# The down product of an MLP turned and taken by Strassen quads, as the up product is

## The chip, the cores and the metric

One core of one Trainium2 chip. The time is the device's, in microseconds, of one execution; the median of three runs is given with the lowest and the highest.

## The reference

One step of a decoder layer (width 1024) over T = 576 rows: a prompt of 512 and eight samples of 8. A mixing part (RWKV-7, FoX, MoBA and stick-breaking heads) comes first; the change doesn't touch it. Then comes the MLP, with D_FF = 4096:

```
x = x + mix @ w_out
h2 = rms_norm(x, mlp_norm)
x = x + square(relu(h2 @ w_mlp_up)) @ w_mlp_down
```

Everything is float32.

## The kernel before

Engines: PE is TensorE, DVE VectorE, ACT ScalarE, POOL GpSimd, SP the queue that issues the loads.

**Products of three parts.** A float32 product is made of three fast ones. Each operand is split in a high part (ACT copies it to type fp32r) and a low part (DVE: raw minus high). `mm3` (lines 905 to 907) issues high x high, high x low, low x high. The raw weights lie in `Wraw`, two buffers of 1 MB, the parts in `WH` and `WL`.

**Quarters.** The MLP runs in four quarters r of D_FF, each an up product (1024 columns of u, channels on the partitions, tokens moving) and a down product. Quarter 0's up product is plain: eight row blocks f of 128 channels, `up_part` and the loop behind it. In quarters 1 to 3 it is four quads (`quad(i)`), each one Strassen step over two row blocks, two halves of the depth and two halves of 288 tokens: seven products in place of eight. A product is four k-steps of `mm3`, 12 matmuls of 288 columns; a quad has 84. They are called P0 to P6 here.

**A quad's weights.** Seven sums of four raw blocks stand in pairs, `form(·, n)`: pair 0 for P0 and P1, 1 for P2 and P3, 2 for P4 and P5, and one form (called pair 3) for P6. POOL makes the sums (four of 128 x 512, lines 873 to 878) once `form_lo(i-1, 3)` is done (`s_lo`), ACT takes high parts (`form_hi`, lines 1943 and 1945), DVE low parts (`form_lo`, 2769 and 2771). The sum for pair 3 goes into its own place, `S4`. The sums of h2 that the mixed products need are made once, in quarter 0 (`turn_forms`, twelve DVE operations of 128 x 1152, with ACT's copies).

**A quad's results.** `copy_p1` (ACT) takes P0's result; `partial_sums` (DVE) makes U2, then U3, then the last quarter B from it; P5 waits for U3, since its bank is used on; `crossed_sums` makes the two crossed quarters when P6 has ended. ACT applies relu and square (`square_u`) and rounds, DVE subtracts (`square_low`, line 2728, two of 128 x 576 for a quad).

**Down.** `down(r)`: tokens standing (128 of them as weights, from U), the weights w_down moving in 512 columns, 2 x 2 parts of four k-steps for each of four token tiles; the 64 sample rows go as plain float32 products (line 1552). DVE adds each bank to x2 (`take_down`), which holds x with the tokens on the partitions. The last additions are stored as y.

**Order.** Each engine's instructions are in an order written out by hand and executed in it; semaphores hold them. In the quad loop DVE has `crossed_sums(i-1)`, `form_lo(i, 3)`, `quad_low(i-1)`, `partial_sums(i)`, then `form_lo(i+1, 0..2)`; ACT has `form_hi(i, 3)`, `relu_crossed(i-1)`, a square, `copy_p1(i)`, a square, `form_hi(i+1, 0..1)`, `relu_last`, `relu_first`, `form_hi(i+1, 2)`.

## Time and profile before

| | |
|---|---|
| median of three runs | 970.32 us (966.54 to 973.47) |
| the profiled execution | 968.15 us, its span 966.4 |
| PE busy | 924.6 us (96%) |
| DVE busy | 540.9 us (56%) |
| ACT busy | 414.0 us (43%) |
| POOL busy | 100.9 us (10%) |
| chain that ended last | PE 83%, DVE 9%, ACT 3%, DMA 2% |
| PE's granted clock, mean | 0.989 of full speed |

The span runs from the first to the last instruction of one profiled execution. A matmul's busy time is longer than its distance to the next one, as matmuls overlap in the array: distances are read from start to start. The chain is followed back from the last instruction, at each step to what released it.

### The profile page before, as it was taken

To read this page: it belongs to the slowest core of one execution; us is meant where nothing else is said; L and a number is where in the kernel's file an instruction comes from. 1 tells how busy PE (TensorE), PEld (TensorE's weight loads), DVE (VectorE), ACT (ScalarE), POOL (GpSimd) and SP (SyncE) were. 2 spreads that over 40 slices of the span, in tenths; PEclk is the share of its full clock that TensorE was granted. 3 is DMA by queue.
4 is the path that set the end of the run, shared out by engine and by line. 5 is a ranking of instruction groups with operands and counts; after the bars stand their busy time and mean duration, and the time that the engine had idled before them with its cause. 6 is when DMAs were issued, how large, how long until landed. Compare 5 with 4: busy or idle time off the path is not lost.

```text
span 966.4 us, 21298 instructions
## 1 busy us (share of the span) xinstructions
PE 924.6 (96%) x8806; PEld 784.0 (81%) x8806; DVE 540.9 (56%) x930; ACT 414.0 (43%) x701; POOL 100.9 (10%) x109
## 2 busy tenths in 40 slices
PE   4999999999999889899999999999999999999998
PEld 3999999999887667675656799978987898789976
DVE  6544576647757843855544754653863386338631
ACT  5235426312242566775355425521751176117610
POOL 0000001114300000000000000003500350026000
PEclk8999999999999999899999999999999999999999
DMA  8222213311202397468995322122322232213212
GB/s 260 67 66 68 66 66 103 104 51 51 81 5 78 128 354 235 143 209 279 349 382 202 137 88 88 44 87 65 110 88 87 55 121 88 87 50 122 93 44 98
DMA packets 63850, 118.33 MB, mean 122 GB/s; under 512 B 5182, under 2 KB 33438, under 8 KB 63754
## 3 DMA queue, kind: packets, MB, share of 16 engines
q1 hardware_dynamic: 60938, 111.68, 34.4%
q0 software_dynamic: 2816, 5.29, 1.7%
q8 instruction: 70, 1.15, 0.5%
q14 instruction: 26, 0.21, 0.1%
HBM read 110.41 MB, written 6.54 MB: 121 GB/s over the span
## 4 chain that ended last, share of the span: by engine, by line
PE 83%; DVE 9%; ACT 3%; DMA 2%; issue 1%; SPq 0%; DVEq 0%; ACTq 0%
PE PS L905 17%; PE PS L906 16%; PE PS L907 16%; PE PS L1066 7%; PE PS L1228 3%; PE PS L1552 3%; PE PS L1298 2%; DVE U L2728 2%; PE PS L1250 2%; PE PS L933 2%; PE PS L1215 2%; PE PS L1334 1%; PE PS L1189 1%; PE PS L1206 1%; PE PS L1436 1%
## 5 line engine op out<-in xcount | busy, mean ns | idle before, releaser
L905 PE MATMUL PS<-WH,U 128*128 128x512 f32 x256 | 101.3, 396 | 0.0
L906 PE MATMUL PS<-WL,U 128*128 128x512 f32 x256 | 99.8, 390 | 0.0
L907 PE MATMUL PS<-WH,U 128*128 128x512 f32 x256 | 99.6, 389 | 0.0
L905 PE MATMUL PS<-WR,HR 128*128 128x384 f32 (+1 forms) x192 | 66.5, 346 | 0.0
L1066 PE MATMUL PS<-AR 64*64 64x64 f32 x1912 | 61.6, 219 | 3.5 <-issue 1.3
L906 PE MATMUL PS<-WR,HR 128*128 128x384 f32 (+1 forms) x192 | 64.6, 336 | 0.0
L2658 DVE TENSOR_TENSOR VQ<-VQ,PS 128x512 f32<-128x512 f32 x40 | 27.4, 687 | 65.9 <-PE PS L907 65.8
L1066 PEld LDWEIGHTS PS<-AR 64*64 64x64 f32 x1912 | 58.6, 135 | 6.8 <-issue 3.9
L1896 ACT ACTIVATE WH<-Wraw 128x2048 fp32r<-128x2048 f32 x18 | 34.3, 1908 | 69.0 <-PE PS L907 68.9
L2675 DVE TENSOR_TENSOR WL<-Wraw,WH 128x2048 fp32r<-128x2048 f32 x18 | 41.3, 2293 | 36.7 <-ACT WH L1896 36.7
L905 PE MATMUL PS<-h2H,WH 128*128 128x288 f32 x208 | 61.4, 295 | 0.0
L906 PE MATMUL PS<-h2L,WH 128*128 128x288 f32 x208 | 61.2, 294 | 0.0
L907 PE MATMUL PS<-h2H,WL 128*128 128x288 f32 x208 | 61.2, 294 | 0.0
L1228 PE MATMUL PS<-cst,AR 128*128 128x128 f32 x384 | 53.5, 284 | 7.8 <-ACT W L1789 5.0
L2728 DVE TENSOR_TENSOR U<-VQ,U 128x576 fp32r<-128x576 f32 x32 | 36.4, 1152 | 43.8 <-ACT U L1931 43.8
L1945 ACT ACTIVATE WH<-Wraw 128x1024 fp32r<-128x1024 f32 x24 | 25.4, 1058 | 82.8 <-PE PS L907 71.5
L905 PEld LDWEIGHTS PS<-WH,U 128*128 128x128 f32 x256 | 48.0, 188 | 15.4 <-issue 5.8
L1228 PEld LDWEIGHTS PS<-cst,AR 128*128 128x128 f32 x384 | 42.4, 143 | 20.8 <-issue 10.3
L905 PE MATMUL PS<-TF,WH 128*128 128x288 f32 x192 | 57.4, 299 | 0.7
L906 PE MATMUL PS<-TF,WH 128*128 128x288 f32 x192 | 56.7, 295 | 0.0
L907 PE MATMUL PS<-TF,WL 128*128 128x288 f32 x192 | 56.5, 294 | 0.0
L907 PEld LDWEIGHTS PS<-WH,U 128*128 128x128 f32 x256 | 48.1, 188 | 10.1
(397 smaller groups left out, 2215.0 us busy)
## 6 DMA issues: line engine op xcount, KB each, us to landing
AR<-in_cache_kv SPq DMA_DIRECT2D x120, 384.0 KB, 4.8
Wraw<-in_w_mlp_down SPq DMA_DIRECT2D x16, 1024.0 KB, 5.1
Wraw<-in_w_mlp_up SPq DMA_DIRECT2D x14, 1024.0 KB, 5.4
W<-in_w_in SPq DMA_DIRECT2D x6, 1536.0 KB, 6.5
QK<-in_cache_kv SPq DMA_DIRECT2D x8, 384.0 KB, 6.3
AR<-in_x_prompt SPq DMA_DIRECT2D x4, 512.0 KB, 5.9
Wraw<-in_w_out SPq DMA_DIRECT2D x2, 1024.0 KB, 6.8
VQ<-in_x_prompt SPq DMA_DIRECT2D x4, 512.0 KB, 5.4
```

The costliest lines, as they stand in the source:

```text
L905: mm(out, lH, rH, start=start, stop=False, skip_group_check=skip)
L906: mm(out, lH, rL, start=False, stop=False, skip_group_check=skip)
L907: return mm(out, lL, rH, start=False, stop=stop, skip_group_check=skip)
L933: last = mm(PS[rows, bank:bank + c1 - c0], hs[k // 6][:, k % 6, :], piece_raw(i)[:, k, c0:c1], start=(k == 0), stop=(k == KT - 1), skip_gr ...
L1066: last = mm(PS[h, base + c * CH:base + (c + 1) * CH], chunked(A)[h, a, c, :], B(h, a, c) if callable(B) else chunked(B)[h, a, c, :], start ...
L1228: last = turn(PS[:, (m % 2) * 512 + bb * 128:(m % 2) * 512 + (bb + 1) * 128], page_home("K", s)[:, bb, (m % 6) * 128:(m % 6 + 1) * 128], i ...
L1552: last = mm(PS[rows, bank * 512:bank * 512 + 256], us[:, kt, :], mlp_place(Wraw, q)[:, k, h * 256:(h + 1) * 256], start=(kt == 0), stop=(k ...
L1896: f(mlp_place(WH, q), mlp_place(Wraw, q), ACT.Copy).then_inc(w_hi, 1)
L1945: ins = f(form_pair(WH, p), raw_pair(i, p), ACT.Copy)
L2658: return tt(x, x, PS[:, bank * 512:(bank + 1) * 512], ADD)
L2675: tt(mlp_place(WL, q), mlp_place(Wraw, q), mlp_place(WH, q).bitcast(F32), SUB).then_inc(w_lo, 1)
L2728: tt(u_low(f), u, u_high(f).bitcast(F32), SUB).then_inc(u_lo, 1)
```

## The change

The down product is turned: y is made with its channels on the partitions (`yT`, 8 x 576, over the place of x2), the weights w_down standing and u moving, and each quarter of it is four quads of the same form as the up quads. With quarters 1 to 3 of up that makes 28 quads (`NQ`), in the order D0, U1, D1, U2, D2, U3, D3, four each; only quarter 0's up product stays plain.

- u's four sums for the mixed products of down are made by DVE (`sum_u`, 288 columns each, three links), their high parts by ACT (`high_sums`, 128 x 1152), their low parts by DVE (`low_sums`). The plain blocks get high parts (`high`) and low parts (`low_ends`, `low_crossed`). `square_u`, the sample rows' own square and `square_low` go, and so do the plain sample products.
- Every quad has POOL's four sums. The fourth now goes into the raw block itself, so it waits for `form_lo(i, 2)`, which reads that block.
- Down quads of quarters 1 to 3 add to yT: one more DVE addition of 288, one of 2 x 288 with both inputs in SBUF, and `first_sum`; those of quarter 0 write it.
- The first down quad of a quarter needs all four pairs of u: PE does three k-steps of P0 to P3, then the fourth of each when the last pair is ready.
- x2 is stored to HBM after the last residual addition, ahead of ACT's first relu of u, and loaded back near the end. The end turns yT back by 40 transposes on PE (24 inside the last quad), adds and stores.
- `turn_forms` stands in one piece in DVE's order, after pair 1 of quarter 0.
- The raw weights come by two loads of 512 KB each in place of one of 1 MB.

```diff
+            Vf = early.enter_context(nc.sbuf_tensor("Vf", [128, 32, 288], F32))
+        VF = sb("VF", [128, 32, 288], F32R)
         with ExitStack() as early:
             Tf = early.enter_context(nc.sbuf_tensor("Tf", [128, 8, 1152], F32))
         TF = sb("TF", [128, 8, 1152], F32R)
...
-
-        crossed = X6[:, 0:2 * 864].rearrange("p (r t) -> p r t", r=2)[:, :, 0:288]
+        yT = VQ[:, 0:8 * T].rearrange("p (d t) -> p d t", d=8)
+        relu = VQ[:, 8 * T:10 * T].rearrange("p (r t) -> p r t", r=2)
+        crossed = VQ[:, 8 * T + 288:8 * T + 864].rearrange("p (r t) -> p r t", r=2)
...
+        def quad_kind(i):
+
+            r, x = divmod(i + 4, 8)
+            return ("up" if x < 4 else "down"), r, x % 4
...
+                if q == 3:
+                    sp.wait_ge(resid_ev, 10)
+                    for i, (t0, nr) in enumerate(TILES):
+                        sp.dma_start(x2_home[t0:t0 + nr, :], x2[0:nr, i, :]).then_inc(y_stored, 16)
+                elif q == NM - 2:
+                    sp.wait_ge(y_stored, 16 * 5)
+                    sp.wait_ge(g_ps, 7 * (NQ - 4))
+                    for i, (t0, nr) in enumerate(TILES):
+                        sp.dma_start(x2b[0:nr, i, :], x2_home[t0:t0 + nr, :]).then_inc(in_resid, 16)
...
                 pool.wait_ge(s_sum, N_T + 4 * i + 3)
-                tt(S4.rearrange("p (k c) -> p k c", k=4), raw_block(q, 0, 1), s2, SUB).then_inc(s_sum, 1)
+                pool.wait_ge(s_lo, N_T + 4 * i + 3)
+                tt(raw_block(q, 0, 1), raw_block(q, 0, 1), s2, SUB).then_inc(s_sum, 1)
...
                 def plain(jj, a):
-                    return h2_block(h2H, jj, a), h2_block(h2L, jj, a)
+                    if kind == "up":
+                        return lambda k: (h2_block(h2H, jj, a)[:, k, :], h2_block(h2L, jj, a)[:, k, :])
+                    which = {(0, 0): B11, (1, 0): B21, (1, 1): B22}[jj, a]
+                    return lambda k: (u_block(k, which, 0), u_block(k, which, 1))
 
                 def mixed(n):
-                    return t_block(TF, n - 1), t_block(TF, n + 3)
+                    if kind == "up":
+                        return lambda k: (t_block(TF, n - 1)[:, k, :], t_block(TF, n + 3)[:, k, :])
+                    return lambda k: (VF[:, 8 * k + n - 1, :], VF[:, 8 * k + 4 + n - 1, :])
 
...
+                first = ((0, plain(0, 0), 0), (1, mixed(3), 3), (2, mixed(2), 1), (3, mixed(1), 2))
+                if kind == "down" and j == 0:
+                    pe.wait_ge(u_dve, 3 * (4 * r + 3))
+                    pe.wait_ge(v_split, 5 + 4 * r + 3)
+                    for n, moving, bank in first:
+                        if n == 2:
+                            forms(1)
+                        product(n, moving, bank, True, range(3))
+                    pe.wait_ge(u_dve, 3 * (4 * r + 3) + 2)
+                    for n, moving, bank in first:
+                        if n == 1:
+                            pe.wait_ge(v_split, 5 + 4 * r + 4)
+                        product(n, moving, bank, False, (3,))
+                    pe.wait_ge(u_dve, 3 * (4 * r + 4))
+                else:
+                    for n, moving, bank in first:
+                        if n == 2:
+                            forms(1)
+                        product(n, moving, bank, True)
                 forms(2)
-                pe.wait_ge(x_copied, 2 * i + 1)
-                product(4, plain(1, 0), X, False)
+                pe.wait_ge(x_copied, copied(i) + 1)
+                if i == NQ - 1:
+                    pe.wait_ge(c_sum, 4 * i)
+                    turn_out(0, range(6))
+                    turn_out(1, range(6))
+                product(4, plain(1, 0), 0, False)
                 pe.wait_ge(c_sum, 4 * i + 2)
-                product(5, mixed(4), Y, False)
+                product(5, mixed(4), 3, False)
+                if i == NQ - 1:
+                    turn_out(2, range(6))
+                    turn_out(3, range(6))
                 forms(3)
                 pe.wait_ge(c_sum, 4 * i + 3)
-                product(6, plain(1, 1), B, False)
...
+            def turn_out(t, ks):
+
+                t0, nr = TILES[t]
+                if t in (2, 3) and 0 in ks:
+                    pe.wait_ge(resid_ev, 10 + t - 1)
+                elif t == 4:
+                    pe.wait_ge(resid_ev, 13)
+                for k in ks:
+                    last = turn(PS[0:nr, y_at(t, k):y_at(t, k) + 128], yT[:, k, t0:t0 + nr], ident)
+                last.then_inc(turned, 1)
+
+            for i in range(NQ):
+                quad(i)
+            pe.wait_ge(c_sum, 4 * NQ)
+            turn_out(4, range(8))
+            for t in range(4):
+                turn_out(t, range(6, 8))
...
+            def high(n, which):
+
+                src = (relu[:, 0, 0:288], relu[:, 1, 0:288], relu[:, 1, 288:T])[which]
+                f(u_block(n % 4, which, 0), src, ACT.Copy).then_inc(u_hi, 1)
+
+            def high_sums(n):
+
+                act.wait_ge(u_dve, 3 * n + 1)
+                f(u_sums(VF, n % 4, 0), u_sums(Vf, n % 4, 1), ACT.Copy).then_inc(u_hi, 1)
...
+            def last_quarter(i):
+
+                c22 = relu[:, 1, 288:T]
                 act.wait_ge(c_sum, 4 * i + 3)
-                link(f(relu[:, 0, 288:T], relu[:, 0, 288:T], ACT.Relu))
+                link(f(c22, c22, ACT.Relu))
+                link(f(c22, c22, ACT.Square))
+                high(pair_no(i), B22)
+
+            def first_quarter(i):
+
+                kind, r, j = quad_kind(i)
                 act.wait_ge(g_ps, 7 * i + 5)
...
+                if kind == "down":
+                    f(yT[:, 2 * j, 0:288], bank288(i, 0), ACT.Copy).then_inc(x_copied, 1)
+                    return
+                c11 = relu[:, 0, 0:288]
+                act.wait_ge(u_dve, 3 * pair_no(i))
+                f(c11, bank288(i, 0), ACT.Relu).then_inc(x_copied, 1)
+                act.wait_ge(x_copied, copied(i + 1))
+                link(f(c11, c11, ACT.Square))
+                high(pair_no(i), B11)
+
+            def crossed_quarters(i):
 
                 act.wait_ge(c_sum, 4 * i + 4)
                 link(f(crossed, crossed, ACT.Relu))
...
+                f(crossed, crossed, ACT.Square).then_inc(u_act, 1)
+                act.wait_ge(u_act, squared(pair_no(i)))
+                high(pair_no(i), B21)
+
+            act.wait_ge(y_stored, 16 * 5)
...
+                if p and n % 2 == 0:
+                    act.wait_ge(u_dve, 3 * p)
+                r = relu[:, n % 2, :]
+                f(halves(r), pair(n % 4), ACT.Relu).then_inc(u_act, 1)
+                act.wait_ge(u_act, relu_at(n))
+                if n % 2 == 0:
+                    link(f(r, r, ACT.Square))
+                    if p == 2:
+                        act.wait_ge(s_sum, 1)
+                    high(p, B11)
+                else:
+                    f(r, r, ACT.Square).then_inc(u_act, 1)
+                    act.wait_ge(u_act, squared(p))
+                    high(p, B22)
+                    high(p, B21)
+                    if n < 4:
+                        split_hi(p + 2)
+                    if n == 5:
+                        form_hi(0, 0)
+                        form_hi(0, 1)
+                    high_sums(p)
+                if n == 3:
+                    for x in range(4):
+                        act.wait_ge(s_sum, x + 1)
+                        f(t_block(TF, x), t_block(Tf, (6, 5, 6, 7)[x]), ACT.Copy).then_inc(s_hi, 1)
+            form_hi(0, 2)
+            for i in range(NQ):
+                kind, r, j = quad_kind(i)
+                was_up = i > 0 and quad_kind(i - 1)[0] == "up"
+                if was_up:
+                    crossed_quarters(i - 1)
+                copy_p1(i)
+                if was_up and kind == "down":
+                    high_sums(pair_no(i - 1))
+                form_hi(i, 3)
+                if was_up and kind == "up":
+                    high_sums(pair_no(i - 1))
+                if i < NQ - 1:
                     form_hi(i + 1, 0)
                     form_hi(i + 1, 1)
+                if kind == "up":
+                    last_quarter(i)
+                if kind == "up" or r == 0:
+                    first_quarter(i)
+                if i < NQ - 1:
+                    form_hi(i + 1, 2)
...
+            def sum_u(n):
+
+                r0a, r0b, r1a, r1b = (relu[:, r, c:c + 288] for r in range(2) for c in (0, 288))
+                t1, t2, t3, t4 = (Vf[:, 8 * (n % 4) + 4 + x, :] for x in range(4))
+                dve.wait_ge(u_act, squared(n))
+                link(tt(t1, r0b, r0a, SUB))
+                link(tt(t2, r1b, t1, SUB))
+                link(tt(t3, r1b, r0b, SUB))
+                tt(t4, r1a, t2, SUB).then_inc(u_dve, 1)
+
+            def low(n, which):
+
+                src = (relu[:, 0, 0:288], relu[:, 1, 0:288], relu[:, 1, 288:T])[which]
+                return tt(u_block(n % 4, which, 1), src, u_block(n % 4, which, 0).bitcast(F32), SUB)
+
+            def low_ends(n):
+
+                dve.wait_ge(u_hi, 4 * n + 2)
+                link(low(n, B11))
+                low(n, B22).then_inc(u_dve, 1)
+
+            def low_crossed(n):
+
+                dve.wait_ge(u_hi, 4 * n + 3)
+                low(n, B21).then_inc(u_dve, 1)
+
+            def low_sums(n):
+
+                dve.wait_ge(u_hi, 4 * n + 4)
+                p = n % 4
+                tt(u_sums(VF, p, 1), u_sums(Vf, p, 1), u_sums(VF, p, 0).bitcast(F32), SUB).then_inc(v_split, 1)
+
...
+                dst = relu[:, 1, 288:T] if kind == "up" else yT[:, 2 * j + 1, 288:T]
+                if kind == "up":
+                    dve.wait_ge(u_hi, 4 * pair_no(i))
+                elif r:
+                    link(tt(dst, dst, U3, ADD))
                 dve.wait_ge(g_ps, 7 * i + 4)
-                dve.wait_ge(u_hi, 8 * r + 2 * j)
-                tt(relu[:, 0, 288:T], B, U3, ADD).then_inc(c_sum, 1)
+                tt(dst, bank288(i, 2), U3 if kind == "up" or not r else dst, ADD).then_inc(c_sum, 1)
+                if kind == "down" and r:
+                    both = yT[:, 2 * j:2 * j + 2, :].rearrange("p d t -> p (d t)")[:, 288:864].rearrange("p (r t) -> p r t", r=2)
+                    link(tt(both, both, U2.unsqueeze(1).to_broadcast([128, 2, 288]), ADD))
+
+            def first_sum(i):
+
+                kind, r, j = quad_kind(i)
+                y = yT[:, 2 * j, 0:288]
+                dve.wait_ge(g_ps, 7 * i + 5)
+                link(tt(y, y, bank288(i, 0), ADD))
 
...
+            for p in range(4):
+                sum_u(p)
+                low_ends(p)
+                low_crossed(p)
+                if p < 2:
+                    split_lo(p + 2)
+                if p == 2:
+                    form_lo(0, 0)
+                    form_lo(0, 1)
+                low_sums(p)
+                if p == 1:
+                    for n in range(1, 5):
+                        turn_forms(n)
+            form_lo(0, 2)
+            for i in range(NQ):
+                kind, r, j = quad_kind(i)
+                if i:
+                    crossed_sums(i - 1)
+                was_up = i > 0 and quad_kind(i - 1)[0] == "up"
+                if i > 1 and quad_kind(i - 2)[0] == "up" and was_up:
+                    low_sums(pair_no(i - 2))
+                if was_up and kind == "down":
+                    sum_u(pair_no(i - 1))
+                    low_ends(pair_no(i - 1))
+                    low_sums(pair_no(i - 1))
+                    low_crossed(pair_no(i - 1))
+                form_lo(i, 3)
+                if was_up and kind == "up":
+                    sum_u(pair_no(i - 1))
+                    low_ends(pair_no(i - 1))
+                    low_crossed(pair_no(i - 1))
+                partial_sums(i)
+                if i == NQ - 1:
+                    take_out(0, 0, range(6))
+                    take_out(1, 1, range(6))
+                if kind == "down" and r:
+                    first_sum(i)
+                if i < NQ - 1:
+                    for p in range(3):
+                        form_lo(i + 1, p)
+            take_out(2, 2, range(6))
+            take_out(3, 3, range(6))
+            crossed_sums(NQ - 1)
+            take_out(4, 4, range(8))
+            for t in range(4):
+                take_out(5 + t, t, range(6, 8))
 
 
 # ---- launch: arrays laid out for the program, one launch, outputs laid out for the reference ----
```

## Rows read from the trace of the kernel before

**Rows 1.** The page's part 1: busy time, share of the span and instructions.

```profile
PE 924.6 (96%) x8806; PEld 784.0 (81%) x8806; DVE 540.9 (56%) x930; ACT 414.0 (43%) x701; POOL 100.9 (10%) x109
```

**Rows 2.** The chain of waits, 560 to 966: start us, us, what.

```profile
572.72 0.87 PE PS L1412 x8
...
618.51 1.88 PE PS L1552 x16
...
685.20 1.66 DVE U L2728
686.88 1.86 DVE U L2728
...
715.81 1.88 PE PS L1552 x16
```

**Rows 3.** Groups by form, 540 to 966: names, shapes, count | busy us, mean ns | idle before.

```profile
L905 PE MATMUL PS<-WH,U 128*128 128x512 f32 x256 | 101.3, 396 | 0.0
...
L905 PE MATMUL PS<-h2H,WH 128*128 128x288 f32 x208 | 61.4, 295 | 0.0
...
L1552 PE MATMUL PS<-Wraw,us 128*64 128x256 f32 x256 | 31.2, 385 | 0.0
...
L2732 DVE TENSOR_TENSOR Tf<-h2H,h2L 128x1152 f32<-128x1152 f32 x4 | 5.4, 1356 | 0.1
...
L2788 DVE TENSOR_TENSOR VQ<-PS,rc 128x288 f32<-128x288 f32 x12 | 5.5, 457 | 2.2 <-PE PS L907 1.9
...
L1958 ACT ACTIVATE VQ<-VQ 128x288 f32<-128x288 f32 x12 | 5.2, 435 | 5.1 <-DVE VQ L2788 5.1
...
L1992 ACT ACTIVATE TF<-Tf 128x1152 fp32r<-128x1152 f32 x4 | 4.7, 1170 | 15.8 <-DVE Tf L2735 15.8
```

**Rows 4.** Timeline of PE, 668 to 708: start us, us, instruction.

```profile
670.27 0.29 PE L905 MATMUL PS<-h2H,WH 128*128 128x288 f32 x1
...
681.42 0.30 PE L905 MATMUL PS<-h2H,WH 128*128 128x288 f32 x1
...
689.66 0.40 PE L905 MATMUL PS<-TF,WH 128*128 128x288 f32 x1
```

**Rows 5.** Timeline of DVE, 681 to 711.

```profile
681.12 1.23 DVE L2771 TENSOR_TENSOR WL<-Wraw,WH 128x1024 fp32r<-128x1024 f32 x1 [0.35 <-ACT WH L1945]
682.26 0.75 DVE L2794 TENSOR_TENSOR VQ<-PS,rc 128x576 f32<-128x576 f32 x1
682.93 0.68 DVE L2769 TENSOR_TENSOR WL<-us,WH 128x512 fp32r<-128x512 f32 x1
...
709.86 0.76 DVE L2728 TENSOR_TENSOR U<-VQ,U 128x576 fp32r<-128x576 f32 x1 [0.83 <-ACT U L1931]
```

**Rows 6.** Timeline of ACT, 681 to 708.

```profile
681.62 0.63 ACT L1943 ACTIVATE WH<-us 128x512 fp32r<-128x512 f32 x1 [0.54 <-PE PS L907]
683.04 0.69 ACT L1968 ACTIVATE VQ<-VQ 128x576 f32<-128x576 f32 x1 [0.79 <-DVE VQ L2794]
```

**Rows 7.** Timeline of POOL, 681 to 708.

```profile
685.06 1.29 POOL L875 TENSOR_TENSOR Wraw<-Wraw 128x512 f32<-128x512 f32 x1
686.31 1.81 POOL L876 TENSOR_TENSOR rc<-rc,Wraw 128x512 f32<-128x512 f32 x1
688.20 1.69 POOL L878 TENSOR_TENSOR us<-Wraw,rc 128x512 f32<-128x512 f32 x1
```

**Rows 8.** Timeline of ACT, 562 to 600.

```profile
583.19 0.65 ACT L1982 ACTIVATE VQ<-PS 128x576 f32<-128x576 f32 x1 [7.18 <-PE PS L1439]
```

**Rows 9.** PE near the start: its timeline, and a window (PE busy first, granted clock third from last).

```profile
20.37 0.61 PE L905 MATMUL PS<-HR,WR 128*128 128x288 f32 x1 [3.58 <-DVE rcL L2075]
...
24.82 0.29 PE L905 MATMUL PS<-HR,WR 128*128 128x288 f32 x1
...
20.00:22.00 2.00, 1.63 (x7) 1.63 (x8) 1.97 (x4) 0.00 (x0) 0.00 (x0) 0.50 0.77 278
```

**Rows 10.** Timeline of the last stretch, 962 to 967.

```profile
962.58 0.42 DVE L2660 TENSOR_TENSOR VQ<-VQ,PS 64x256 f32<-64x256 f32 x1
```

More of the change, by code:

```diff
@@ L551, in pair_free, with relu_at, squared, copied @@
         def pair_free(i, p):
-            r, j = i // 4 + 1, i % 4
-            return pair_used(i - 1, p) if j else mlp_used(8 * r - 2 + p // 2)
+            return pair_used(i - 1, p) if i else (u_ps, 6 + p // 2 * 2)
+        def relu_at(f):
+            return f + f // 2 + 1
+        def squared(n):
+            return 3 * n + 3 if n < 4 else 9 + n
+        def copied(i):
+            return sum(2 - (quad_kind(x)[0] == "down" and quad_kind(x)[1] > 0) for x in range(i))
         def form(ring, n):
@@ L1431, in up_part @@
                 t = slice(a * 288, (a + 1) * 288)
-                out = pair(f)[:, a, :]
+                out = pair(f % 4)[:, a, :]
                 pe.wait_ge(w_hi, q + 1)
@@ L1470, in quad, with product @@
             def quad(i):
-                r, j = i // 4 + 1, i % 4
-                X, Z, Y, B = (quad_bank(i, n) for n in range(4))
-                def product(n, moving, bank, start):
+                kind, r, j = quad_kind(i)
+                def product(n, moving, bank, start, ks=range(4)):
                     wH, wL = form(WH, n), form(WL, n)
-                    for k in range(4):
-                        last = mm3(PS[:, bank * 512:bank * 512 + 288], (wH[:, k, :], wL[:, k, :]),
-                                   (moving[0][:, k, :], moving[1][:, k, :]), start and k == 0, k == 3, skip=not start)
-                    last.then_inc(g_ps, 1)
+                    out = bank288(i, bank)
+                    for k in ks:
+                        last = mm3(out, (wH[:, k, :], wL[:, k, :]), moving(k), start and k == 0, k == 3, skip=not start or len(ks) < 4)
+                    if 3 in ks:
+                        last.then_inc(g_ps, 1)
@@ L1562, in _, with y_at @@
-            down(0)
-            for r in range(1, NR):
-                for j in range(4):
-                    quad(4 * (r - 1) + j)
-                down(r)
+                product(6, plain(1, 1), 2, False)
+            def y_at(t, k):
+                if t == 4 or k < 6:
+                    return (t % 2 * 2 if t < 4 else 0) * 512 + k * 128
+                return (4 + t) * 512 + (k - 6) * 128
+            def turn_out(t, ks):
[4 more added lines that the diff above has]
+                    pe.wait_ge(resid_ev, 13)
+                for k in ks:
+                    last = turn(PS[0:nr, y_at(t, k):y_at(t, k) + 128], yT[:, k, t0:t0 + nr], ident)
+                last.then_inc(turned, 1)
@@ new lines, in crossed_sums @@
+                b = quad_bank(i, 2)
+                src = PS[:, b * 512:(b + 2) * 512].rearrange("p (r t) -> p r t", r=2)[:, :, 0:288]
+                dst, more = crossed, U2.unsqueeze(1).to_broadcast([128, 2, 288])
+                if kind == "down":
+                    dst = yT[:, 2 * j:2 * j + 2, :].rearrange("p d t -> p (d t)")[:, 288:864].rearrange("p (r t) -> p r t", r=2)
+                    if r:
+                        more = dst
+                tt(dst, src, more, ADD).then_inc(c_sum, 1)
@@ new lines, in _ @@
+            form_lo(0, 2)
+            for i in range(NQ):
+                kind, r, j = quad_kind(i)
+                if i:
+                    crossed_sums(i - 1)
[21 more added lines that the diff above has]
+                        form_lo(i + 1, p)
```

360 lines of the change are left out of this document (95 added, 265 removed).

## Prediction

> **What bounds the kernel now.** I read the page's engine line first: PE works 96% of the span [rows 1]. The chain that ended last, cut to the MLP, says where: blocks of products with nothing between them, and only in the up quads two short stretches in which DVE and not PE is followed [rows 2]. So the MLP is bound by PE, with DVE close behind.
>
> The first product of a down block stands at 618.51 and 715.81 [rows 2]: one quarter is 97.3 us. Its quads begin at 670.27 [rows 4], so down is 51.8 us and the four up quads are 45.5. A quad is 84 matmuls of 288 columns; the first takes 11.15 us (670.27 to 681.42, [rows 4]), 0.133 us each, a product of 12 of them 1.6 us. The next quad loses 0.3 us: its sixth product (call the seven P0 to P6) starts at 689.66, with a gap in front of it [rows 4].
>
> That small loss is the thing to read. DVE's orders before P5's partial sums are two subtractions of the squares, and these took 1.66 and 1.86 us [rows 2]; the same instruction takes 0.76 at 709.86, when POOL is still [rows 5]. POOL's second, third and fourth sum stand at 685.06, 686.31 and 688.20 [rows 7]. The first subtraction starts at 685.20, inside POOL's second sum, and ends 0.51 after that sum has ended (686.35). POOL's third, due at 686.31, then takes 1.81 and not 1.29: it ends 1.26 after the subtraction. The second subtraction ends 0.62 after that one. They take turns, each held for the other's whole instruction. U2 and U3 (one input in PSUM) take their usual 0.46 during the fourth sum.
>
> The Trainium skill (SBUF — State Buffer, Who interferes with whom) says it as a rule: a DVE instruction with two SBUF inputs against a GpSimd instruction that reads SBUF is an exclusive lock, and with one such input there is no contest. If it were shared bandwidth instead (1.77/0.76 = 2.3 times slower), sum_u would take 4.3 us rather than the 5 worked out below, some 0.7 less per quad.
>
> **What the change removes.** The down products in 512 columns (three kinds of 256) and the 256 of the sample rows [rows 3]: 51.8 us per quarter. Instead four quads of 84 matmuls: 4 x 11.15 = 44.6. PE gains 7.2 per quarter, 28.8 us in all. Seven products for eight is only part of that: 288-column matmuls pay 0.133 where 9/16 of 512's 0.229 would be 0.129.
>
> **What it adds to an up quad.** Per pair of row blocks: four sums of 288 columns (sum_u, chained), three low parts of 288 and one of 1152 on DVE. Nearest rows: 0.46 for 288 (from PSUM, same size), 1.36 for 1152 [rows 3]; in a row, 0.49 when linked, else 0.37. It takes away two of 0.76. I now walk one up quad that follows an up quad, t = 0 at the end of form_lo(i, 2), in each engine's own order:
> - crossed_sums ends 0.66 (as 682.35 to 683.01 in [rows 5]). POOL's fourth sum now waits for form_lo(i, 2), so it runs to 1.37 and low_sums behind it to 2.65.
> - ACT: relu and square of the crossed quarters 0.7 each, high part 0.43, copy_p1 0.4, form_hi(i, 3) 0.63 [rows 3, 6]: done at 3.4. form_lo(i, 3) 0.68 [rows 5]: 4.13. This releases POOL's next three sums.
> - sum_u starts 4.05, so exactly against POOL. Its first sum gets in first (4.5); then one POOL sum (1.2) and one DVE sum (0.3) in turn: 9.05. Without the lock: 5.98.
> - low_ends and low_crossed: 10.27. U2, U3: 11.12. P5 may start at 11.2 and the quad ends two products later, 14.4. B's sum: 11.60.
> - ACT: high_sums 1.17 to 10.26, form_hi(i+1, 0) and (1) 1.06 each to 12.2, last_quarter and first_quarter (six of 0.43) to 14.74, form_hi(i+1, 2) to 15.7; form_lo(i+1, 2) 1.22: 16.98, where the loop closes.
>
> So the loop is 17.0 us where PE needs 11.15. The bound from the other side, with no turn lost to POOL, is the same walk with 5.98: 14.0. Even a perfect order can't be below the locked work: DVE with two SBUF inputs 3.4 (three forms) + 0.6 + 1.9 + 1.3 + 1.3 = 8.5, POOL 4 x 1.3, together 13.7. (Before: 5.4 + 5.2 = 10.6, just under 11.15.) The SP queue isn't late: a raw block is asked for at form_lo(i-1, 3), a whole loop before POOL needs it. I take 17.0, since the order puts sum_u right behind what starts POOL. The first up quad of a quarter has no sum_u: 11.2. The second begins with form_lo late (3.55 after its P0): 14.4 + 3.55 = 17.95. Up: 11.2 + 17.95 + 17 + 17 = 63.1 against 45.5.
>
> **First down quad of a quarter.** PE now waits for low_sums of the third pair, 5.0 after the quad before it ended; 36 matmuls (4.8) to 9.9, then 3 of P0. Only then can ACT do copy_p1, high_sums (1.17) and DVE low_sums (1.36): 13.4. Nine more matmuls 14.6, three products 19.4; the next form_lo(·, 0) is 0.5 late behind POOL: 19.95. The other three hold 11.15: their locked work is 4.0 + 0.5 + 0.7 + 5.2 = 10.4. Down: 53.4. **A quarter: 116.5 against 97.3, +19.2, three times +57.7.**
>
> **First quarter.** Up to the end of the up products PE is unchanged; the copy of x2 to HBM and ACT's wait for it fit before 583.19, ACT's first relu [rows 8], 16 us after the last residual is summed. DVE is then booked out: sums and lows of two pairs, two splits (2.2 each), and twelve turn_forms operations of 1.36 in a row, from 601.3 to 618.8. ACT's copies stand between them, so pair 2 is relu'd at 617.4, not 608.9. POOL's first sums fall into it too. low_sums(2) ends at 628.5, and there D0 starts, 10 late. Inside it 1.3 for P5 and 0.9 at its end: 642.0; three more quads: 675.5 against 670.3. **+5.2.** The bound on the other side is -7.2, if DVE kept up.
>
> **Tail.** 24 transposes (0.109 each, [rows 2]) inside the last quad, 2.6. After its last product: crossed sum 1.2, 8 transposes 1.1, an addition of 1024 columns 1.2, four of 256 at 0.42: 5.2 against two additions of 0.42 before, the last to 963.0 [rows 10]. The store behind is alike. **+6.9.**
>
> **Sum.** 5.2 + 57.7 + 6.9 = +69.8. Then the clock: after 3.58 us without work PE's granted clock is 0.50 (1.2 GHz), where 288 columns last 0.24 [rows 9]. Gaps of 3 to 5 us come back in every late quad. At half speed 24 matmuls take 2.6 more, but in an up quad that mostly runs inside the loop of DVE and ACT (0.2). In the first down quads and D0 PE is on the path: 4 x 2.6 at most; I take half, with the rest +6. So +76: span 966.4 to 1042, the profiled time 968.15 to 1044. The median of the runs is 970.3, 2 above it: 1046.
>
> **Rivals.**
> - The loop without POOL's turns (14.0): up quads 3 less each, 9 of them, 27 less: 1019. For it: POOL's start might slip past sum_u. Against: both hang on form_lo(i, 3). 0.17.
> - PE stays the bound, the gain arrives: 970.3 - 28.8 + 6.9 = 948, faster. One mechanism: the new DVE work lies beside the products. It decides the sign where all late quads and D0's start together lose less than 28.8 - 6.9 = 21.9. The nine late up quads alone lose 9 x 2.55 = 23 by the locked work of 13.7, which speaks against it. 0.07.
> - The clock costs in full: every gap makes the whole next stretch run at 1.2 GHz, 5 us in each of 12 late quads and 10 in D0: 1046 + 64 = 1110 at worst, 1080 half of it. In the trace PE was back at 2.4 GHz before 24.82, 4.5 us into its matmuls (0.29 again, [rows 9]), so I give it 0.14. The Trainium skill (TensorE: Matmul & The Clock Gate, Part 1) speaks for it: idle PE falls to 1.2 GHz and must earn 2.4 back.
> - The forecast, +60 to +90: 0.57. A mixture between rivals, +10 to +45 or near nothing: 0.05.
>
> **How the numbers follow.** The time is the forecast's. The range, 1000 to 1080, takes in the first rival and half of the third's cost. A measurement of this kernel (966.5 to 973.5 in three runs) tells about 1%. Faster: 0.07; same: 0.04; slower: 0.89.
>
> **What would show it.** In up quads after up quads, P5 idle some 5 us until DVE's U3, start to start 16 to 18 us, the t sums of sum_u 1.3 to 1.6 us each from the second on; first down quads 19 to 23 with the longest waits on low_sums; other down quads 11.2 without gaps; DVE and ACT in the chain in place of PE; D0's start at 628. It would be wrong if sum_u's instructions took 0.46 throughout, or P5 never waited.

## The result and the profile after

| | before | after |
|---|---|---|
| median of the runs, us | 971.05 (966.54 to 973.47, 4 runs) | 1048.84 (1045.52 to 1052.62, 4 runs) |
| profiled span, us | 966.4 | 1044.3 |
| mean granted clock | 0.989 | 0.953 |

The changed kernel is slower: ratio 1.081, 95% interval 1.075 to 1.087. The first rows of the page after (busy time, then PE's share of each fortieth and its granted clock):

```profile
PE 927.2 (89%) x9166; PEld 830.7 (80%) x9166; DVE 678.4 (65%) x1135; ACT 465.0 (45%) x781; POOL 186.5 (18%) x173
...
PE   4999999999998998989999969977699678978696
...
PE 67%; DVE 17%; ACT 7%; issue 3%; POOL 2%; DMA 2%; SPq 0%; ACTq 0%; DVEq 0%; POOLq 0%
```

PE's busy time hardly moved (924.6 in [rows 1]): fewer columns, but some of them at half speed. What moved is DVE, 137.5 us more, and POOL, 85.6 more. The chain that ended last now follows DVE for 17% of the span and ACT for 7%, and PE's digits have dips, one group in each of three quarters. What ended PE's waits, in order of size (us in total, times, longest us):

```profile
PE PS L916 <- DVE rc L2819: 40.8, 9, 6.1
PE PS L916 <- DVE VF L2808: 28.6, 7, 10.3
```

L2819 is U3, the sum that P5 waits for, and its nine waits are the nine late up quads. L2808 is low_sums: once at D0 (10.34) and twice in each first down quad. One late up quad on DVE (start us, us, instruction):

```profile
705.00 0.75 DVE L2850 TENSOR_TENSOR VQ<-PS,rc 128x576 f32<-128x576 f32 x1
705.66 2.08 DVE L2808 TENSOR_TENSOR VF<-Vf,VF 128x1152 fp32r<-128x1152 f32 x1
...
708.52 0.69 DVE L2773 TENSOR_TENSOR WL<-Wraw,WH 128x512 fp32r<-128x512 f32 x1 [0.78 <-ACT WH L1935]
709.12 0.45 DVE L2783 TENSOR_TENSOR Vf<-VQ 128x288 f32<-128x288 f32 x1
709.61 1.43 DVE L2784 TENSOR_TENSOR Vf<-VQ,Vf 128x288 f32<-128x288 f32 x1
711.08 1.43 DVE L2785 TENSOR_TENSOR Vf<-VQ 128x288 f32<-128x288 f32 x1
712.54 1.40 DVE L2786 TENSOR_TENSOR Vf<-VQ,Vf 128x288 f32<-128x288 f32 x1
...
715.58 0.46 DVE L2819 TENSOR_TENSOR rc<-PS,rc 128x288 f32<-128x288 f32 x1
...
721.69 0.75 DVE L2850 TENSOR_TENSOR VQ<-PS,rc 128x576 f32<-128x576 f32 x1
```

From one crossed_sums (L2850) to the next is the loop, 16.69 us. sum_u is four instructions of one size: the first gets in ahead of POOL (0.45), the other three take 1.4 each. U3, of the same 288 columns but with one input in PSUM, takes 0.46. POOL is still by then; in the kernel before, U3 took as long inside POOL's fourth sum (688.20 to 689.89, [rows 7]):

```profile
689.15 0.46 DVE L2784 TENSOR_TENSOR rc<-PS,rc 128x288 f32<-128x288 f32 x1
```

PE in a late up quad and in the first down quad of that quarter, after the change:

```profile
716.09 0.40 PE L916 MATMUL PS<-TF,WH 128*128 128x288 f32 x1 [3.74 <-DVE rc L2819]
...
741.25 0.58 PE L916 MATMUL PS<-usR,WH 128*128 128x288 f32 x1 [3.50 <-DVE VF L2808]
...
752.28 0.40 PE L916 MATMUL PS<-VF,WH 128*128 128x288 f32 x1 [2.94 <-DVE VF L2808]
...
759.00 0.37 PE L916 MATMUL PS<-usR,WH 128*128 128x288 f32 x1 [0.50 <-ACT WH L1937]
```

And the same stretches as windows (us, then busy time of PE, PEld, DVE, ACT, POOL, granted clock third from last):

```profile
705.66:722.36 16.70, 12.96 (x86) 12.73 (x85) 13.96 (x17) 9.05 (x15) 5.57 (x5) 0.90 0.19 63
741.25:752.28 11.03, 8.08 (x40) 7.85 (x40) 3.84 (x8) 1.98 (x3) 0.00 (x0) 0.73 0.00 0
759.00:770.20 11.20, 11.20 (x85) 11.20 (x85) 9.28 (x12) 4.26 (x6) 5.75 (x4) 1.00 0.29 95
```

The last is an ordinary down quad: PE without a gap, at full clock, 11.2 us.

**The sum, in the profiled execution.** The first up quad starts at 674.70 (670.27 in [rows 4]): +4.4. The three quarters from there take 117.75, 118.44 and 118.7 (the last without its 24 transposes), 354.9 against 3 x 97.3 = 291.9: +63.0. The rest is the tail, +10.5. Together +77.9, the difference of the spans.

### The profile page after: what moved, and what is told of

The parts are those of the page before. It is cut to its first block, busy times and chain, and to the rows that moved or that the text cites. A ratio compares the mean times of both kernels' runs of the same rounds, so it can differ in the third digit from the quotient of the medians.

```text
span 1044.3 us, 22590 instructions
## 1 busy us (share of the span) xinstructions
PE 927.2 (89%) x9166; PEld 830.7 (80%) x9166; DVE 678.4 (65%) x1135; ACT 465.0 (45%) x781; POOL 186.5 (18%) x173
## 4 chain that ended last, share of the span: by engine, by line
PE 67%; DVE 17%; ACT 7%; issue 3%; POOL 2%; DMA 2%; SPq 0%; ACTq 0%; DVEq 0%; POOLq 0%
PE PS L916 13%; PE PS L918 13%; PE PS L917 13%; PE PS L1077 7%; PE PS L1239 3%; PE PS L1309 2%; ACT WH L1937 2%; PE PS L1261 2%; PE PS L944 2%; PE PS L1226 1%; DVE Vf L2784 1%; DVE WL L2775 1%; DVE Vf L2785 1%; DVE Vf L2786 1%; PE PS L1345 1%
## 5 line engine op out<-in xcount | busy, mean ns | idle before, releaser
L916 PE MATMUL PS<-TF,WH 128*128 128x288 f32 x192 | 61.2, 319 | 40.8 <-DVE rc L2819 40.8
L2775 DVE TENSOR_TENSOR WL<-Wraw,WH 128x1024 fp32r<-128x1024 f32 x56 | 71.7, 1280 | 35.3 <-ACT WH L1937 35.2
L1937 ACT ACTIVATE WH<-Wraw 128x1024 fp32r<-128x1024 f32 x56 | 58.8, 1051 | 68.5 <-POOL Wraw L885 61.0
L916 PE MATMUL PS<-VF,WH 128*128 128x288 f32 x256 | 78.3, 306 | 8.8 <-DVE VF L2808 8.8
L883 POOL TENSOR_TENSOR rc<-Wraw 128x512 f32<-128x512 f32 x28 | 38.6, 1379 | 226.9 <-DVE Tf L2739 140.4
L918 PE MATMUL PS<-VF,WL 128*128 128x288 f32 x256 | 77.7, 303 | 0.0
L917 PE MATMUL PS<-VF,WH 128*128 128x288 f32 x256 | 77.6, 303 | 0.0
L916 PEld LDWEIGHTS PS<-TF,WH 128*128 128x128 f32 x192 | 38.9, 202 | 42.8 <-DVE rc L2819 42.8
L889 POOL TENSOR_TENSOR Wraw<-Wraw,rc 128x512 f32<-128x512 f32 x28 | 36.2, 1292 | 162.9 <-DVE WL L2775 162.9
L917 PE MATMUL PS<-TF,WH 128*128 128x288 f32 x192 | 60.1, 313 | 0.0
L916 PEld LDWEIGHTS PS<-VF,WH 128*128 128x128 f32 x256 | 50.6, 198 | 9.6 <-DVE VF L2808 9.5
L1791 ACT ACTIVATE W<-PS 128x512 f32<-128x512 f32 x72 | 40.3, 593 | 32.7 <-PE PS L1239 32.7
```

The source lines that it names most:

```text
L883: tt(s1, raw_block(q, 1, 0), raw_block(q, 1, 1), ADD).then_inc(s_sum, 1)
L889: tt(raw_block(q, 0, 1), raw_block(q, 0, 1), s2, SUB).then_inc(s_sum, 1)
L916: mm(out, lH, rH, start=start, stop=False, skip_group_check=skip)
L917: mm(out, lH, rL, start=False, stop=False, skip_group_check=skip)
L918: return mm(out, lL, rH, start=False, stop=stop, skip_group_check=skip)
L1791: f(KTr[m % 4], PS[:, (m % 2) * 512:(m % 2 + 1) * 512], ACT.Copy).then_inc(kt_ev, 1)
```

## The experiments

The span is a poor measure between them: the MLP's start moves from execution to execution (the last scaling of rows on DVE starts at 567.4 to 573.7). So besides the time I give "the rest", from that instruction to the span's end, in the one profiled execution of each kernel: 397.6 before, 476.9 after. The loop of a late up quad is the distance of two crossed_sums. Each set had its own runs of the kernel before, with medians of 967.3, 970.5 and 970.2. A single run has no interval; there the trace decides. Diffs are cut to their core.

**a1_pool8: is it POOL?** POOL's four sums shrink from 512 to 8 columns (the weight sums, so the products' numbers, are left out). The edit, for each of the four:

```diff
-                tt(s1, raw_block(q, 1, 0), raw_block(q, 1, 1), ADD).then_inc(s_sum, 1)
+                b = lambda x, y: raw_block(q, x, y)[:, :, 0:2]
+                c1, c2 = s1[:, :, 0:2], s2[:, :, 0:2]
+                tt(c1, b(1, 0), b(1, 1), ADD).then_inc(s_sum, 1)
```

> POOL's four sums are cut from 512 to 8 columns, so most of the sums of weights are missing; all waits stay. Theory (turns between DVE and POOL, and the loop from form_lo(i, 2) to form_lo(i+1, 2)): the second to fourth sum of sum_u take 0.46 us instead of 1.43, the loop of an up quad after an up quad falls from 16.7 to 14.0, nine times 2.7; the first down quads lose 2 less each; in all about -32: 1017. Rival (the turns cost nothing on the path, the order alone does): the loop stays above 16 and the total within 5 us of 1049. Rival (DVE's work hides without POOL): up quads at 11.2, total about 985 or less.

Measured: 1014.07 us, ratio 1.049 (1.046 to 1.052); rest 441.9, 35.0 less. Loop 13.87, sum_u 0.45, 0.46, 0.51, 0.46:

```profile
821.26 0.75 DVE L2852 TENSOR_TENSOR VQ<-PS,rc 128x576 f32<-128x576 f32 x1
...
825.88 0.46 DVE L2786 TENSOR_TENSOR Vf<-VQ,Vf 128x288 f32<-128x288 f32 x1
...
835.13 0.75 DVE L2852 TENSOR_TENSOR VQ<-PS,rc 128x576 f32<-128x576 f32 x1
```

So POOL's sums, by holding DVE and by standing in the loop, are 35 of the 79 us. With no POOL at all to speak of, the kernel is still 5% slower than before. One part of the expectation missed: the first down quads are not 2 us shorter but take 17.3 to 18.4 (17.4 to 17.8 after the change). The gain is in the up quads, 10.5 to 11.7 us per quarter.

**a2_sum8: turns or shared bandwidth?** From the second quarter on sum_u, high_sums and low_sums work on 8 columns (the operands' sums are left out); POOL keeps its 512.

```diff
+                if n >= 4:
+                    r0a, r0b, r1a, r1b, t1, t2, t3, t4 = (z[:, 0:8] for z in (r0a, r0b, r1a, r1b, t1, t2, t3, t4))
```

> From quarter 1 on sum_u, high_sums and low_sums work on 8 of 288 columns (most of u's sums are stale); POOL is untouched. Exclusive turns: the short sums still wait for a whole POOL sum each, so the second to fourth still take about 1.2 us though their own work is some 0.15; the loop falls only by 1.0 to 15.7; first down quads lose about 3 less: total about 1030. Rival (shared bandwidth): they take 0.2 to 0.4 us, the loop falls to about 14.2 and the total to about 1015.

Measured: 1021.12 us (one run); rest 449.7, 27.2 less. Loop 15.3 to 15.55. DVE's four and POOL's two beside them:

```profile
835.77 0.16 DVE L2786 TENSOR_TENSOR Vf<-VQ 128x8 f32<-128x8 f32 x1
835.96 1.28 DVE L2787 TENSOR_TENSOR Vf<-VQ,Vf 128x8 f32<-128x8 f32 x1
837.27 0.17 DVE L2788 TENSOR_TENSOR Vf<-VQ 128x8 f32<-128x8 f32 x1
837.47 1.15 DVE L2789 TENSOR_TENSOR Vf<-VQ,Vf 128x8 f32<-128x8 f32 x1
```

```profile
835.93 1.29 POOL L883 TENSOR_TENSOR rc<-Wraw 128x512 f32<-128x512 f32 x1 [2.76 <-DVE WL L2774]
837.29 1.30 POOL L885 TENSOR_TENSOR Wraw<-Wraw 128x512 f32<-128x512 f32 x1
```

An instruction with 0.16 us of work takes 1.28, to within 0.02 of the end of POOL's sum: it is held for the whole of the other, not slowed in proportion. That is the rule which the prediction took from the Trainium skill (SBUF — State Buffer, Who interferes with whom), and it decides against shared bandwidth. The gain was larger than expected: the third short sum got in 0.02 before POOL's next (837.27, 837.29), so two of three turns were paid, and the first down quad's middle wait fell from 2.94 to 0.84.

**a3_pool_late: can POOL wait?** POOL starts its sums only when DVE is done with the pair's lows.

```diff
+                if i and quad_kind(i - 1)[0] == "up" and i > 1 and quad_kind(i - 2)[0] == "up":
+                    pool.wait_ge(u_dve, 3 * (pair_no(i - 2) + 1))
```

> POOL starts its sums of a quad behind an up quad pair only when sum_u and the low parts of the pair are done. The turns are gone (sums at 0.46) and P5 waits less, but form_hi(i+1, 0) and (i+1, 1) now wait for POOL. Theory (a loop through all four engines): the loop stays at 17 us, the wait moves from P5 to the next quad's P0; total 1045 to 1055. Rival (the turns themselves are the cost): loop 14, total about 1020.

Measured: 1054.05 us (one run); rest 480.8, 3.9 more. Loop 17.15. All of sum_u takes 0.46, and nothing is won: in one loop P5 waits 3.27, P0 0.97 for an operand that comes from POOL's sums, and P4 1.05 for ACT's copy_p1, which is late in its turn. The line that shows it (ACT idle for POOL's late sum):

```profile
839.92 1.06 ACT L1939 ACTIVATE WH<-Wraw 128x1024 fp32r<-128x1024 f32 x1 [2.95 <-POOL Wraw L887]
```

The turns taken by themselves are not the cause. The loop is a chain form_lo, POOL's sums, form_hi, form_lo through three engines. In the changed kernel sum_u ends together with POOL's third sum (713.94 and 713.63), and ACT goes on from there; put one behind the other, as here, POOL's sums end the wait.

**b1_sumfirst, b2_sumfirst_act: the order of the late up quads.** b1 puts sum_u and the lows ahead of form_lo(i, 3), which starts POOL; b2 adds ACT's last and first quarter ahead of form_hi(i+1, 0).

```diff
-                form_lo(i, 3)
                 if was_up and kind == "up":
                     sum_u(pair_no(i - 1))
                     ...
+                form_lo(i, 3)
```

```diff
+                early = was_up and kind == "up"
+                if early:
+                    last_quarter(i)
+                    first_quarter(i)
                 if i < NQ - 1:
                     form_hi(i + 1, 0)
```

> In up quads behind up quads DVE makes sum_u and the low parts before form_lo(i, 3) instead of behind it: sum_u runs where POOL is still and takes 0.46 a sum. POOL starts 2.4 us later for it. Theory (a loop through all engines): loop 16.1 to 16.4 instead of 16.7, the wait at P5 mostly gone and one at P0 in its place; total 1041 to 1048. Rival (the turns are the cost): loop 14, total about 1020.

> As the one before, and ACT makes last_quarter(i) and first_quarter(i) before form_hi(i+1, 0) and (1), so they no longer stand behind a wait for POOL. Theory: loop 14.7 to 15.0, total about 1031. Rival (ACT's order is off the path): as the kernel before it, 1044.

Measured: b1 1042.91 us, 1.077 (1.073 to 1.080), rest 471.0 (-5.9), loop 16.19; b2 1032.45 us, 1.064 (1.061 to 1.067), rest 460.8 (-16.1), loop 14.85. All of sum_u is 0.46 in both. b2's loop on DVE:

```profile
835.29 0.75 DVE L2854 TENSOR_TENSOR VQ<-PS,rc 128x576 f32<-128x576 f32 x1
...
846.71 1.23 DVE L2779 TENSOR_TENSOR WL<-Wraw,WH 128x1024 fp32r<-128x1024 f32 x1 [3.67 <-ACT WH L1937]
...
850.13 0.75 DVE L2854 TENSOR_TENSOR VQ<-PS,rc 128x576 f32<-128x576 f32 x1
```

ACT in the same loop, at its last quarter:

```profile
843.08 0.45 ACT L1961 ACTIVATE VQ<-VQ 128x288 f32<-128x288 f32 x1 [2.02 <-DVE VQ L2831]
```

Taking sum_u's turns away gives 0.5 of a loop of 16.7; moving ACT's work off the chain gives another 1.3. ACT waits for DVE (2.02 here, 2.33 for crossed_sums) and DVE for ACT (3.67), and neither for POOL: what is left of the loop in b2 is DVE and ACT one behind the other. The gain does not all arrive: low_sums of the third pair stands where it stood, and the wait at the first down quad's start grows from 3.5 to 6.9.

**b3_high_first, b4_lowsums_early: the first down quad.** b3: ACT's high_sums ahead of copy_p1. b4: DVE's low_sums one step earlier, ahead of form_lo(i+1, 2).

```diff
-                copy_p1(i)
                 if was_up and kind == "down":
                     high_sums(pair_no(i - 1))
+                copy_p1(i)
```

```diff
-                if i > 1 and quad_kind(i - 2)[0] == "up" and was_up:
-                    low_sums(pair_no(i - 2))
...
                     for p in range(3):
+                        if p == 2 and was_up and kind == "up":
+                            low_sums(pair_no(i - 1))
```

> In first down quads ACT makes high_sums before copy_p1, which waits for P0's end. Theory: the wait in the middle of those quads (2.94 us) goes, three times 3: total about 1040. Rival (low_sums waits for something else): no change.

> DVE makes low_sums of a pair before form_lo(i+1, 2), where it stood idle for 1.76 us, instead of behind the next crossed_sums. Theory: the wait at the start of first down quads (3.5 us) goes, and copy_p1 and what hangs on it come 2.9 earlier; up quads unchanged; three times 2.9: total about 1040. Rival: the wait only moves to the middle of the quad, total unchanged.

Measured: b3 1040.13 us, 1.072 (1.069 to 1.075), rest 470.4 (-6.5): the middle wait of 2.94 is gone, the next P0 is 1.44 late where it was 0.50. b4 1037.09 us, 1.068 (1.065 to 1.072), rest 466.2 (-10.7): the start's 3.5 becomes 0.36 to 0.94 at P0's last step, the middle's 2.94 stays. Each of the two waits on low_sums is thus a cost by itself, 2.2 to 3.6 us per quarter.

**a4_fill, c3_fill2: the clock.** Spare 128-column matmuls (into a free bank) stand where PE waits: in a4 20 at the start of each first down quad, 15 in its middle and 22 in the late up quads; in c3 30, none and 33.

```diff
+                def fill(count):
+                    for _ in range(count):
+                        mm(PS[:, quad_bank(i - 1, 1) * 512 + 288:quad_bank(i - 1, 1) * 512 + 416],
+                           h2H[:, 0, 0:128], h2H[:, 0, 0:128], start=True, stop=True, skip_group_check=True)
```

> PE runs 22 spare matmuls of 128 columns before it waits for U3 in up quads, 20 at the start and 15 in the middle of first down quads of quarters 1 to 3, into a free bank; nothing else changes. They should keep the granted clock up. Theory (the clock costs only where PE is on the path): up quads unchanged, first down quads 1.5 to 2.6 less each, total -4 to -8: about 1043. Rival (the clock is a main cost): total -20 or more. If the spare matmuls are longer than the waits: slower by what they run over.

> As a4_fill, but with 30 spare matmuls at the start of first down quads and 33 in the up quads, so that PE has hardly a gap there, and none in the middle of first down quads, where they stood on the path. Theory: up quads unchanged at 16.7, the first stretch of first down quads runs at 0.133 a matmul instead of 0.24, 2.6 less each, three times: total about 1041. Rival (clock off the path there too): no change; rival (the clock is a main cost): -20.

Measured: a4 1055.04 us, 1.091 (1.088 to 1.094), rest 480.1 (+3.2), where a gain of 4 to 8 was expected. Its first down quads are 18.6 to 18.8 us from start to start and not shorter. A gap of 1.30 us remained at the start, yet the products behind it ran at full clock. But the 15 spare matmuls in the middle stood ahead of products that had their operands and took 1.6, and the half-speed stretch now came behind the middle wait of 2.95. The start, and both stretches as windows (granted clock third from last):

```profile
745.75 0.37 PE L916 MATMUL PS<-usR,WH 128*128 128x288 f32 x1 [1.30 <-DVE VF L2817]
```

```profile
745.75:752.00 6.25, 6.25 (x50) 6.25 (x50) 2.42 (x6) 0.00 (x0) 0.00 (x0) 1.00 0.00 0
755.75:761.90 6.15, 6.15 (x25) 6.15 (x26) 5.02 (x8) 2.02 (x2) 4.02 (x3) 0.50 0.51 171
```

c3, with none in the middle: 1045.86 us, 1.079 (1.075 to 1.083), rest 474.2 (-2.7), where a gain of 8 was expected; mean clock 0.970. Two of its first down quads take 15.93 and 15.03 (17.75 and 17.41 after); in the third a gap of 1.73 remained and it took 17.4. The first of the three, then the third:

```profile
744.87 0.37 PE L916 MATMUL PS<-usR,WH 128*128 128x288 f32 x1 [0.21 <-DVE VF L2816]
753.19 0.40 PE L916 MATMUL PS<-VF,WH 128*128 128x288 f32 x1 [2.94 <-DVE VF L2816]
...
979.48 0.58 PE L916 MATMUL PS<-usR,WH 128*128 128x288 f32 x1 [1.73 <-DVE VF L2816]
```

The loop of the up quads stays 16.7 (17.25 twice). The clock is a small term, and in the up quads it lies inside the loop, as predicted.

**c2_turn_short: D0's start.** turn_forms with 8 operations for 12 (so some sums of h2 are left out).

```diff
-                return tt(t_block(Tf, n), t_block(Tf, x), t_block(Tf, y), SUB)
+                return tt(t_block(Tf, n), h2_block(h2H, 0, 0).bitcast(F32), h2_block(h2L, 0, 0).bitcast(F32), SUB)
...
-                    link(h2_raw(3, 0, 1))
-                    link(h2_raw(7, 0, 0))
...
```

> turn_forms without its four sums of h2 (eight DVE operations of 1.36 us in place of twelve, the sums of h2 replaced by one block less its low part). Theory (D0 starts late because DVE is booked out without a gap): D0's wait falls from 10.3 to about 4.8, total -5.6: about 1043. Rival (D0 waits for ACT or POOL): the wait stays above 8.

Measured: 1047.05 us (one run); rest 474.8, 2.1 less where 5.6 were expected. D0's wait fell from 10.34 to 6.12, so the twelve operations are indeed on the way to D0, and the first up quad comes 4.8 earlier, counted from the MLP's start; but the loops are then 17.2 and not 16.7. P5 and P6 run wholly at half speed there, and crossed_sums waits for P6:

```profile
736.70 1.23 DVE L2771 TENSOR_TENSOR WL<-Wraw,WH 128x1024 fp32r<-128x1024 f32 x1 [1.76 <-ACT WH L1937]
738.29 0.76 DVE L2846 TENSOR_TENSOR VQ<-PS,rc 128x576 f32<-128x576 f32 x1 [0.37 <-PE PS L918]
```

**c1_light: does it hold without all of it?** a1's and a2's cuts together, and the low parts of u too, at 8 columns (POOL's sums and the turned operands' numbers are left out).

```diff
-                return tt(u_block(n % 4, which, 1), src, u_block(n % 4, which, 0).bitcast(F32), SUB)
+                c = slice(0, 8 if n >= 4 else 288)
+                return tt(u_block(n % 4, which, 1)[:, c], src[:, c], u_block(n % 4, which, 0)[:, c].bitcast(F32), SUB)
```

> From quarter 1 on all work that turned quads add for u's operands (sum_u, high_sums, low_sums, low_ends, low_crossed) is cut to 8 of 288 columns and POOL's sums of weights to 8 of 512; PE's work, all waits and all orders stay. What is left is PE's own gain and the first quarter. Theory (PE's part of the sum is right: down quads save 7.2 a quarter, and DVE, POOL and ACT are the loss): up quads behind up quads at 11.2 to 12, first down quads at 13 to 14; with D0's late start and the tail about 960 to 975, that is about the kernel before. Rival (the loop is in the handing over, not in the work): up quads stay above 13, total 990 or more.

Measured: 978.09 us (one run), 3 above the end of what was expected; rest 405.6, 71.3 less. The first three up quads of a quarter take 11.15 to 11.35 each, and the fourth 11.7 to 11.8 without the wait behind it, so PE is nearly the bound again there. Yet this lies 8 above the 397.6 of before, not below: D0 is still 8.9 late, and the first down quad still waits 3.08 and 0.84 for the order it stands in. Of the change's gain on PE (28.8 by the prediction) nothing would be left even so.

**c4_all_orders: the best version tried.** The edits of b2, b3 and b4 in one, on DVE:

```diff
+                        if p == 2 and was_up and kind == "up":
+                            low_sums(pair_no(i - 1))
...
                     low_crossed(pair_no(i - 1))
+                form_lo(i, 3)
                 partial_sums(i)
```

> The four changes of order together (b1 with b2, b3, b4), the same work. Theory: they act on different waits, so the gains of b2 (12 of span), b3 and b4 (4 each) add up or a little more: 1010 to 1027. It can't reach the kernel before: DVE's and POOL's exclusive work is 13.7 a late up quad against PE's 11.15. Rival (one of them is the true bound and the rest follows): about 1000 or less.

Measured: 1021.59 us (five runs), ratio 1.053 (1.049 to 1.057); rest 450.0, 26.9 less. The parts do not add up (16.1 + 6.5 + 10.7 = 33.3): the loop is 15.7, not b2's 14.85. DVE shows where the 0.85 goes:

```profile
838.14 0.46 DVE L2787 TENSOR_TENSOR Vf<-VQ 128x288 f32<-128x288 f32 x1 [1.47 <-ACT VQ L1983]
...
848.07 1.22 DVE L2779 TENSOR_TENSOR WL<-rc,WH 128x1024 fp32r<-128x1024 f32 x1
849.21 1.35 DVE L2812 TENSOR_TENSOR VF<-Vf,VF 128x1152 fp32r<-128x1152 f32 x1
850.47 1.22 DVE L2779 TENSOR_TENSOR WL<-Wraw,WH 128x1024 fp32r<-128x1024 f32 x1
```

low_sums (L2812) now stands between two form_lo that have no idle time left between them, 1.3 us on the chain, and where it stood before, ahead of sum_u, DVE is idle for 1.47 waiting for ACT's square. The early low_sums for the third pair alone was not tried. Still 5% slower than before.

## Where the prediction held and where it missed

1046 us was predicted, 1048.84 measured; for the profiled span 1042, and 1044.3. The direction and the mechanism are those of the forecast. In "the rest", which leaves out where the MLP starts, the change costs 79.3 us where 76 was forecast, and the difference is about the tail's. That the profiled span comes closer (+77.9) is luck: the MLP started 1.4 earlier in that execution. Term by term:

- **PE's own time.** A down quad without waits 11.15 predicted, 11.12 to 11.2 measured.
- **The first quarter, +5.2.** D0 at 628.5 and 10 late; measured 627.04 and 10.34. Inside D0 no wait of P5 was found (1.3 predicted), the 0.9 at its end was (0.88), and the half clock took some 2 (14.2 less 11.15 and 0.88). The up quads at 675.5; measured 674.70, in an execution whose MLP began 1.4 earlier than the one before (567.42, 568.78), so 5.8 and not 4.4 are the change's. c2 shows that the turn_forms operations are on its way.
- **The late up quads' loop, 17.0.** Measured 16.7 (17.1 once). sum_u was put at 1.3 to 1.6 each from the second on, measured 1.40 to 1.44. It ended 8.9 after form_lo(i, 2) and not 9.05, most of the 0.3. The bound of the same walk without POOL's turns was 14.0, and a1 gave 13.87. The second up quad, 17.95 by the prediction, took 18.4, 19.7 and 20.1. P5's start isn't the reason: it came 13.5 to 14.6 after the quad's, before the 14.75 of the prediction. But P5 and P6, put at 3.2, took 4.8 to 5.7, as part of them ran at half speed. This lies mostly inside the loop, as predicted, and shortens the waits that follow: P5 waits 3.2 to 3.8 in five of the six later quads (some 5 predicted), and the start of the first down quad is 3.5 late (2.4 in the last quarter), not 5.0. From the first up quad to the first down quad: 68.1 predicted, 66.6, 67.6 and 67.7 measured.
- **The first down quads.** The waits of 2.94 in the middle and 0.50 behind were found where they were put. But the half clock cost all of its time there: 17.75 less 11.15, 2.94 and 0.50 leaves 3.2 us per quad, some 0.3 of it the last matmuls before the waits running out, where I had taken half of 2.6. The half-speed stretch has 25 matmuls (741.25 to 747.35); in the other two quarters a first one is shorter, and another comes behind the middle wait. This term was mis-sized, by 1.5 to 2 us per quarter; in the sum the shorter up part offsets part of it.
- **The other down quads** held 11.15, as the locked work of 10.4 allows.
- **The tail, +6.9.** Measured +10.5. Here a step failed: "The store behind is alike." The arithmetic before it is near (from the last product's end at 1032.2 to DVE's last addition at 1036.7: 4.5 against 5.2). But before, only one store was left to issue after the last addition (at 963.03, 0.51 us), and the span ended 3.4 after that addition ended. Now all five stores have their rows finished in the last 2.5 us and are issued one behind another:

```profile
1033.07 1.94 PE L1560 MATMUL PS<-cst,VQ 128*64 128x128 f32 x16 [0.85 <-DVE VQ L2850]
1034.17 2.54 DVE L2860 TENSOR_TENSOR AR<-AR,PS 64x1024 f32<-64x1024 f32 x5 [1.16 <-PE PS L1560]
1035.41 0.51 SPq L838 DMA_DIRECT2D out_y_sample<-AR  x1
1035.97 3.97 SPq L838 DMA_DIRECT2D out_y_prompt<-AR  x4
```

The last one's issue ends at 1039.94, 3.2 after the last addition, and the span ends at 1044.3, 7.6 after it. 7.6 less 3.4 is the 4.2 that is missing. Turned, the down product's rows are complete in all channels only at the very end, and this is paid at the stores too. No run took it apart.

- **The rivals.** PE as the bound needed late quads and a D0 that lose less than 21.9 us together; the three quarters alone came out 63 us longer, not 21.6 shorter. Even c1, with the added work nearly free, does not come below before. The loop without turns was real as a bound but not what happened. The clock in full would have been 1080 to 1110: the half-speed stretches had only 13 to 25 matmuls, and behind the waits at 752.28 (2.94 us) and 953.45 (3.19 us) there was none. The Trainium skill (TensorE: Matmul & The Clock Gate, Part 1) says that idle PE falls to 1.2 GHz and has to earn 2.4 back; the trace agrees behind 14 of the 16 waits of 2.4 us and more (granted 0.51 from 741.25 to 747.30, 0.24 us for 288 columns, 0.133 later), and not behind those two. Its cost here was about 9 us in the first down quads, most of the rest lying inside the loops.

What the runs show of the 79 us: POOL's sums are 35 (a1); cutting the whole of the new DVE, ACT and POOL work gives 71 (c1); the clock is at most some 12 and c3 won 3 of them back.

## What to carry to other kernels

A saving of products on a PE-bound kernel is worth only what the other engines have left over: here DVE and POOL had 10.6 us of mutually exclusive work in 11.15 us of PE, and the new operand sums made it 13.7. By this count alone the three late quads of a quarter cost 7.7 us, more than the 7.2 that PE saves. What was paid is 28: the loop took 16.7 in the order as written, and 14.85 in the shortest one tried (b2), where DVE and ACT wait for each other and not for POOL. Before adding such sums, add up DVE's instructions with two SBUF inputs and POOL's in one loop, as one sum; then walk the chain through all engines, since making POOL wait (a3) removed the turns and won nothing, while the order of ACT's work (b2) won more than that of DVE's (b1). Look at the last store as well: here an output that became complete all at once at the end had its five stores issued one behind another.
